# Reordering the steps of a causal convolution and of its transfer queue in an eight-core decoder trunk

## The diff under test

Norms g and h of all tiles, and f of tiles 2 and 3, yield two more steps between squares and sums. In the convolution's first half the first taps come at step 4 of the second projection and the first two products at its steps 6 and 7, inside it. In its second half, eight products instead of six are emitted ahead of `e`. In the SyncE queue, each store and each reload become steps of their own (`zout`, `zin`, `bout`, `bin`); the reload of BBR's first part comes after the last store of ZT, and the last reload of ZR after the two reloads of BBR.

```diff
@@ norm(nid)
             emit(('nsq', nid, a))
             yield
         yield
+        if nid[0] in 'gh' or nid in (('f', 2), ('f', 3)):
+            yield
+            yield
         emit(('nsum', nid, bank()))
@@ z_tile(t)
             emit(('z', t, j, bank(), bank()))
+            if j % 4 == 3:
+                emit(('zout', t, j // 4))
+                if (t, j) != (NTI - 1, KC - 1):
+                    emit(('zin', t, j // 4))
+                else:
+                    emit(('bin', 0, 0))
             yield
@@ ln_half(h), silu(c)
             if c == 3:
-                emit(('back', h, 0))
+                emit(('bout', h, 0))
+                if h == 1:
+                    emit(('bin', h, 0))
@@ finish_half(h)
-        emit(('back', h, 1))
+        emit(('bout', h, 1))
+        emit(('bin', h, 1))
+        if h == 0:
+            emit(('zin', NTI - 1, 1))
         emit(('again', h))
@@ stages(), the second projection
     for j in range(4):
         steps(z1, 1)
         steps(sg, 1)
+        if j == 0 or j > 1:
+            steps(c0, 1)
         bg.step(4)
-        if j == 2:
-            steps(c0, 1)
         if j % 2 == 1:
             ada(*halves.pop(0))
     bg.finish(('c', 2))
-    steps(c0, 2)
     bg.add(('c', 3), norm(('c', 3)))
@@ stages(), ahead of the products e
     steps(c1, 4)
     for h in range(4):
         free(('pw1', h))
-    steps(c1, 2)
+    steps(c1, 4)
     emit(('csp',))
     e0, e1 = e_tile(0), e_tile(1)
@@ sync(sp)
-            elif k == 'z' and st[2] % 4 == 3:
+            elif k in ('zout', 'zin'):
...
-            elif k == 'back':
+            elif k == 'bout':
...
+            elif k == 'bin':
+                _, h, half = st
+                i = 2 * h + half
                 sp.wait_ge(*C['bout%d' % i].at())
                 if h == 0:
                     sp.wait_ge(*PE.at('z', 2 + half, KC - 1))
```

More of the change, by code:

```diff
@@ L1705, in sync @@
                 s.dma_start(out=CTXF, in_=scT_d[:, :, :, :]).then_inc(*C['ctx'].landed())
-            elif k == 'z' and st[2] % 4 == 3:
-                _, t, j, bg, bv = st
-                h, tb, half = t // 2, t % 2, j // 4
-                i = 2 * t + half
+            elif k in ('zout', 'zin'):
+                _, t, half = st
+                h, tb, i = t // 2, t % 2, 2 * t + half
                 cs = slice(4 * half, 4 * half + 4)
[L1711 to L1721, removed]
+                if k == 'zout':
+                    sp.wait_ge(*DVE.at('z', t, 4 * half + 3))
+                    if t == 0:
+                        sp.wait_ge(*DVE.at('halo0'))
+                    s.dma_start(out=ZD[t][:, :, cs, :].rearrange("p q c s -> p q (c s)"),
+                                in_=ZT[:, :, cs, :].rearrange("p q c s -> p q (c s)")).then_inc(*C['zout%d' % i].landed())
+                else:
+                    sp.wait_ge(*C['zout%d' % i].at())
+                    if t == 2:
+                        sp.wait_ge(*DVE.at('sred'))
+                    src = ZD[t].rearrange("(b i) q c s -> (i q) b c s", b=4)[:, :, cs, :]
+                    s.dma_start(out=ZR[h][:, tb, :, cs, :].rearrange("p b c s -> p b (c s)"),
+                                in_=src.rearrange("p b c s -> p b (c s)")).then_inc(*C['zin%d' % i].landed())
             elif k == 'sy':
```

## What the kernel has to compute

```python
def conv_module(h, ctx, w_pw1, b_pw1, w_dw, b_dw, ln_g, ln_b, w_pw2, b_pw2):
    a = h @ w_pw1 + b_pw1
    z = a[..., :D_MODEL] * jax.nn.sigmoid(a[..., D_MODEL:])
    full = jnp.concatenate([ctx.astype(z.dtype), z], axis=1)
    y = lax.conv_general_dilated(full, w_dw[:, None, :], ...) + b_dw   # one filter per channel
    y = jax.nn.silu(layernorm(y, ln_g, ln_b))
    return y @ w_pw2 + b_pw2, full[:, -CONV_CTX:, :]

# in each layer i:
h = modulate(rmsnorm(x, norm_mix_g[i]), sh1, sc1)
x = x + g1 * mixer(h)                       # conv_module (i = 0) or gmlp_module (i = 1)
h = modulate(rmsnorm(x, norm_ffn_g[i]), sh2, sc2)
x = x + g2 * swiglu(h, ffn_w_gate[i], ffn_w_up[i], ffn_w_down[i])
```

## Baseline

| | |
|---|---|
| times of three runs | 1878.43, 1902.85, 2067.87 us |
| profiled execution, its own time | 1877.4 us |
| its span, slowest core (core 5) | 1875.9 us (cores: 1854.1 to 1875.9) |
| TensorE busy | 1672.6 us (89%) |
| VectorE busy | 910.1 us (49%) |
| ScalarE busy | 593.2 us (32%) |
| mean granted TensorE clock, core 5 | 0.959 |

### Its profile

The page is one execution under the profiler, slowest core; times in us unless marked ns, Lnnn a source line. Parts: engine busy times, 40 slices in busy tenths (PEclk is TensorE's granted clock), DMA queues, the critical chain, the costliest instruction groups (busy, mean ns, idle before and its releaser), DMA issues.

```text
span 1875.9 us, 27268 instructions; the slowest of 8 cores (1854.1 to 1875.9 us)
## 1 busy us (share of the span) xinstructions
PE 1672.6 (89%) x10184; PEld 815.1 (43%) x10184; DVE 910.1 (49%) x1570; ACT 593.2 (32%) x864; POOL 69.8 (4%) x118
## 2 busy tenths in 40 slices
PE   1777988858999999999889899988899999999996
PEld 1335545423444444444344443434334444444443
DVE  1355574654444355343556555654443343453445
ACT  2445554755311111115233333435451111111143
POOL 1110000000000000000000000000000000000000
PEclk9999989979999999999989999999999999999999
DMA  9972479053343336250506730434320301140013
GB/s 178 211 191 49 86 165 218 13 157 96 59 75 59 66 47 118 51 90 1 109 16 133 180 130 23 145 71 158 99 46 1 68 2 34 38 84 15 1 58 124
DMA packets 41893, 162.34 MB, mean 87 GB/s; under 512 B 3328, under 2 KB 15360, under 8 KB 27778
## 3 DMA queue, kind: packets, MB, share of 16 engines
q0 software_dynamic: 17568, 112.87, 29.7%
q1 hardware_dynamic: 24196, 47.73, 7.7%
HBM read 214.07 MB, written 27.72 MB: 129 GB/s over the span
## 4 chain that ended last, share of the span: by engine, by line
PE 71%; DVE 9%; ACT 8%; DMA 7%; issue 5%; DVEq 0%; ACTq 0%; POOL 0%; SPq 0%; POOLq 0%
PE PS L809 71%; DMA Wada<-w_ada 2%; DMA scr_z<-ZT 1%; DVE ST L1554 1%; DMA scr_b<-BBR 1%; DMA Wgo<-scr_wo 1%; ACT L1064 1%; DVE X L1316 1%; DVE VNB L1313 1%; DVE TMh L1316 1%; DVE X L1308 1%; DVE SG L1313 1%; DVE TMf L1316 1%; ACT V L1237 1%; DVE ST L1316 1%
## 5 line engine op out<-in xcount | busy, mean ns | idle before, releaser
L1216 ACT ACTIVATE SGT<-PS 128x512 f32<-128x512 f32 x176 | 104.7, 596 | 687.7 <-PE PS L809 643.3
L1308 DVE TENSOR_TENSOR HID<-SGT,PS 128x512 bf16<-128x512 f32 x176 | 120.7, 687 | 411.7 <-PE PS L809 384.8
L809 PE MATMUL PS<-HID,Wd 128*128 128x512 bf16 (+1 forms) x1440 | 313.7, 374 | 2.9 <-DVE HID L1308 1.7
L1316 DVE SCALAR_TENSOR_TENSOR X<-PS,MOD,X 128x512 f32<-128x512 f32 (+1 forms) x392 | 262.9, 733 | 106.3 <-PE PS L809 106.3
L809 PEld LDWEIGHTS PS<-HID,Wd 128*128 128x128 bf16 x1440 | 139.3, 98 | 166.1 <-issue 8.3
L809 PE MATMUL PS<-Hf,Wg 128*128 128x512 bf16 x704 | 173.1, 390 | 26.2 <-ACT Hf L1120 23.7
L809 PE MATMUL PS<-Hf,Wu 128*128 128x512 bf16 x704 | 168.6, 383 | 0.0
L809 PE MATMUL PS<-Hh,Wg 128*128 128x512 bf16 x704 | 168.3, 382 | 0.0
L809 PE MATMUL PS<-Hh,Wu 128*128 128x512 bf16 x704 | 166.9, 380 | 0.0
L809 PE MATMUL PS<-Hc,Wpw 128*128 128x512 bf16 x512 | 121.6, 398 | 23.9 <-ACT Hc L1120 17.7
L809 PE MATMUL PS<-UM,Wgo 128*128 128x512 bf16 x512 | 122.2, 402 | 15.1 <-DVE UM L1308 4.2
(11 more groups left out here) (206 smaller groups left out, 1561.0 us busy)
## 6 DMA issues: line engine op xcount, KB each, us to landing
Wada<-w_ada POOLq DMA_DIRECT2D x24, 1024.0 KB, 12.0
Wgu<-scr_wu POOLq DMA_DIRECT2D x12, 1024.0 KB, 5.3
Wgo<-scr_wo POOLq DMA_DIRECT2D x12, 1024.0 KB, 5.2
Wg<-w_gate POOLq DMA_DIRECT2D x10, 1024.0 KB, 12.2
Wu<-w_up POOLq DMA_DIRECT2D x10, 1024.0 KB, 12.7
Wd<-w_down POOLq DMA_DIRECT2D x10, 1024.0 KB, 13.2
X<-xp SPq DMA_DIRECT2D x8, 1024.0 KB, 17.6
Wpw<-w_pw POOLq DMA_DIRECT2D x6, 1024.0 KB, 18.1
```

Of the source, the lines that this page charges most:

```text
L809: ins = pe.engine.matmul(out, lhsT=a, rhs=m, start=(start and i == 0), stop=(stop and i == n - 1))
L1216: a.activation(out=SGT[place][hc % 2], in_=PS[:, b1, :], func=AF.Silu).then_inc(*ACT.did('sg', l, u, t, hc))
L1308: return v.tensor_tensor(out=out, in0=in0, in1=in1, op=op)
L1316: return v.scalar_tensor_tensor(out=out, in0=in0, scalar=s, in1=in1, op0=op0, op1=op1)
```

## Measured

The edit hardly moved the run time (-0.18%).

The changed kernel takes 1875.84 us (median of 20 runs) against 1878.6 us (20 runs): the ratio is 0.9982, with a 95% interval of 0.9974 to 0.9989, so it is faster by 0.18%, about 3 us.

A forecast was written before the change was run, and what follows sets the result against it. TensorE, busy 89% of the span, was taken as the bound, so only its idle time could return: 7 + 3 + 15 - 4 = 21 us of 1877, about 1856, taken as 1858 us; 8 in 10 between 1840 and 1880.

The forecast's parts named there:

- the norms: Norms Hh, Hg, Hf: two more steps between squares and sums return 15 us; later Hf rows cost up to 4 us.
- the sum of 21: Whole kernel: 7 + 3 + 15 - 4 = 21 us returned of the profiled 1877 us.
- the convolution and the queue, forecast at 10 us together: Around the second pointwise products: 7 us from TensorE's wait there, 3 us from finishing the second-half convolution early and first taps.
- TensorE's wait for BBC would go: Start of second pointwise products: reload about 8 us earlier and two convolution pairs ahead together return about 7 us.
- 3 us for the early taps and the end of the second half: Second half's convolution ends inside the second tile: 3 us for its last sums and the second projection's first taps.
- 15 of 18 us of waits for squares: Norms Hh, Hg and about half of Hf: two more steps between squares and sums return 15 of 18 us.
- Two Hf tiles lose up to 4 us by later rows: Hf norms end two steps later; two tiles are used at once, so waits for finished rows may grow 4 us.
- The other side: Before first feed-forward: late norms and convolution evictions crowd ScalarE, Hf wait outgrows all returns, about 1886 us; no separate chance.

## Looking back

### Why the prediction was wrong

The forecast was a gain of about 20 us; measured were 3 us (0.9982). Measured by parts, as ratios to the kernel before: the convolution's order alone (its first taps and products earlier in the second projection, and eight products instead of six ahead of the second pointwise products) 0.9923, about 14 us gained; the two more steps between the squares and the sum of a norm alone 1.0015, 3 us lost; and the new order of the transfer queue, as the difference between the changed kernel (0.9982) and the changed kernel with the old queue order (0.9941), 0.41%, 8 us lost. The first two multiply to 0.9938, and the changed kernel with the old queue order, which has just these two, measured 0.9941.

**The main cause of the outcome is the transfer queue**: it took back 8 of the 14 us that the convolution's order returns, and the norm steps another 3. Its new order puts the last reload of ZR, the convolution's input (0.5 MB), between the reload of BBC, the input of the second pointwise products, and the reload of X, the residual stream to which VectorE adds these products. X then comes too late to move ahead of the first feed-forward weights, and beside these the queue moves 0.19 MB in 5 us where it moved 1.2 MB before they started. VectorE waited 10.8 to 18.0 us for the second part of X on seven of the eight cores, and on the slowest core TensorE stood 10.78 us for the convolution's taps, which VectorE makes behind that add. Shown in three ways: with the ZR reload put one place further forward the kernel took 1865.4 us, with the weights held until that part of X had landed 1866.3 us, and with the old queue order 1864.9 us, all against 1875.3 us for the kernel before on the same chip. In the first two the stretch from the first of these products to the first feed-forward matmul took 57 us on every core, where the change has 66.7 in the mean and the kernel before 62.7.

**The main error of the forecast is another one, the norms.** Their net 11 us (15 for waits of TensorE for a norm's squares, less 4 for finished rows that come later) came out as 3 lost: 14 of the 18 us between the sum of 21 and the 3 measured. The other 4 are the convolution and the queue, forecast at 10 us together and measured at 14 less 8.

Point by point:

- *TensorE's wait for BBC would go, returning 7 us, because stores posted early bring the reload forward by about 8 us and two pairs fill the rest.* The wait went. The reload came 4.6 us sooner, but the queue's own part in that was 0.8 us. This step failed, and it decided what the change returned: it followed the chain only as far as the BBC reload and did not ask what the products need next. They need X, which is issued in the same queue behind that reload, and the change put half a megabyte more in front of it. The trace of the kernel before hinted at it: VectorE already waited up to 6.4 us for X there. The wait's price was also set too low: behind it the first 16 products took 5.09 us, where the same take 3.62 us in the kernel after.
- *3 us for the early taps and the end of the second half.* Too small: together with the eight products they returned 14 us (8 to 20 by the interval, 12.5 by the medians) where I had 10 for all of the convolution and queue. Whether the taps or the products carry it is open.
- *15 of 18 us of waits for squares come back from two more steps.* This step failed too, and it is the largest single error in the sum. The waits for squares fell by 10.2 us, but the norm steps alone made the kernel 0.15% slower. I priced the waits and not what TensorE would wait for after them: the waits for finished rows Hf, for the tiles Uf and MOD and for reloaded mixer weights grew by 8.8 us, and all waits together went from 183.9 to 185.0 us. That ScalarE has no slack there would explain Uf and Hf, which it writes, but not MOD or the weights; it was not tested.
- *Two Hf tiles lose up to 4 us by later rows.* Right in size: with the norm steps alone the wait for Hf rows grew by 3.1 us. The convolution's order alone raised it by another 6.2 us (24.0 to 30.2), which the forecast did not have.
- *The other side: late norms and evictions crowd ScalarE before the first feed-forward, about 1886 us.* A loss came at this place, but by VectorE waiting for a transfer.

Three things stay open. The convolution's order shortens the path to the first feed-forward by only 3 us in the mean of the profiled cores (351.8 to 348.6 us), while the runs say 12 to 14 us of the slowest core. Part of this is that the cores drew together: they reach the first feed-forward within 3 us of each other instead of 10.9, and the slowest core 6.6 us sooner (349.2 against 355.8). The rest lies in later stages whose code the convolution's order does not touch, and no run isolates it; the stretch from the gated mixer to the second feed-forward, 5 us shorter in the changed kernel, took 441.6 us with the norm steps alone and 439.6 before, so the norm steps alone did not shorten it. Second, whether the eight products are worth anything without the early taps rests on one time. Third, the queue's 8 us were measured beside the other two parts; the new queue order by itself was not run.

The Trainium skill ("DMA: Bandwidth & Descriptors", section "Queues, rings and completion order") says that each DMA engine takes turns between the queues that have work, packet by packet. The trace agrees: from 301 to 306 us the two queues moved 95 and 94 packets. As the weights' packets are larger (0.75 MB against 0.19 MB), equal turns left SyncE's queue, with X in it, a fifth of the bytes.

### What to carry to other kernels

Before moving a transfer within a queue, list what stands behind it and what else will be moving then: the place to protect is the stretch before a large competing load starts. Where the transfer that is brought forward also releases that load, as the BBC reload does here, that stretch grows no longer. A wait that ends on one transfer is worth no more than the distance to the next thing its consumer needs, here the operand of the add behind the product. A wait of TensorE for ScalarE that is removed by putting other products between may come back as other waits, as 10.2 us did here; compare the sum of all waits before counting it.

### What the runs showed of the hardware

Two queues on the same 16 DMA engines shared packets here, not bytes: weights and SyncE's queue moved 103 and 102 packets in one stretch of 5 us, 105 and 105 in another, with 0.75 and 0.21, 0.73 and 0.22 MB. The float32 reload, in packets of about 2 KB beside weights in packets of 7 KB, was therefore left 0.2 MB in 5 us, where the queue moved 1.2 MB without the weights: far below half.

The eight cores did not feel this alike, and no run shows why. After the change the stretch from the second pointwise products to the first feed-forward took from 57.2 us (core 6) to 72.2 us (core 7) with the same program, and the spans of the cores spread over 27.8 us instead of 21.8; so the mean of the cores gained 2.5 us in the profiled executions and the slowest, which is the metric, 0.8.
